# Paired attention blocks and per-slot fill counts in a two-block transformer kernel

**Trace summary.** How to read it: one execution, slowest core, us unless ns; L and a number is a source line. 1 busy time by engine, 2 the same in 40 slices (tenths; PEclk the granted TensorE clock), 3 DMA queues, 4 the chain that set the end, 5 groups by cost and what they waited for, 6 DMA issues and landing times.

```text
span 2716.4 us, 35911 instructions
## 1 busy us (share of the span) xinstructions
PE 2622.1 (97%) x12876; PEld 2127.0 (78%) x12876; DVE 1154.7 (43%) x2091; ACT 1001.0 (37%) x1602; POOL 1036.7 (38%) x442
## 2 busy tenths in 40 slices
PE   6999998999999999999999999999999999999998
PEld 4788887777777688888888888888666667888887
DVE  6544226675444214654413644123444456422212
ACT  4222236353444444322333332223554335322221
POOL 0444452233333245344454444452221224444443
PEclk9999998999999899899999999999999999999999
DMA  6555431122222223355532554332111222223232
GB/s 259 204 194 196 132 117 50 55 69 73 86 84 81 81 94 138 106 194 196 186 124 70 178 190 158 101 124 100 47 46 57 84 71 95 84 93 100 93 108 94
DMA packets 78570, 313.31 MB, mean 115 GB/s; under 512 B 9072, under 2 KB 11888, under 8 KB 69008
## 3 DMA queue, kind: packets, MB, share of 16 engines
q1 hardware_dynamic: 65520, 238.22, 26.6%
q10 hardware_dynamic: 12960, 73.86, 7.6%
HBM read 309.91 MB, written 2.13 MB: 115 GB/s over the span
## 4 chain that ended last, share of the span: by engine, by line
PE 84%; DVE 7%; issue 5%; ACT 3%; POOL 0%; DMA 0%; DVEq 0%; ACTq 0%; SPq 0%; POOLq 0%
PE bank L1735 23%; PE bank L1737 23%; PE bank L1736 23%; PE bank L1776 2%; PE bank L1777 2%; PE bank L1778 2%; PE pair L1946 1%; PE pair L2012 1%; PE bank L2022 1%; PE bank L2030 1%; PE bank L2166 1%; DVE h_lo L1170 1%; DVE lev L1395 1%; DVE lev L1394 1%; PE bank L2150 1%
## 5 line engine op out<-in xcount | busy, mean ns | idle before, releaser
L536 POOL TENSOR_TENSOR w_lo<-raw,w_hi 128x1024 fp32r<-128x1024 f32 x414 | 1018.8, 2463 | 1627.4 <-ACT w_hi L580 1566.2
L580 ACT ACTIVATE w_hi<-raw 128x1024 fp32r<-128x1024 f32 x420 | 444.0, 1059 | 1115.7 <-PE bank L1737 1088.9
L1735 PE MATMUL bank<-h_hi,w_hi 128*128 128x512 f32 x2064 | 833.6, 404 | 5.5 <-POOL w_lo L536 4.0
L1737 PE MATMUL bank<-h_hi,w_lo 128*128 128x512 f32 x2064 | 807.5, 391 | 0.0
L1736 PE MATMUL bank<-h_lo,w_hi 128*128 128x512 f32 x2064 | 806.1, 391 | 0.0
L1735 PEld LDWEIGHTS bank<-h_hi,w_hi 128*128 128x128 f32 x2064 | 389.9, 189 | 98.7 <-issue 17.1
L1737 PEld LDWEIGHTS bank<-h_hi,w_lo 128*128 128x128 f32 x2064 | 388.6, 188 | 83.3
L1736 PEld LDWEIGHTS bank<-h_lo,w_hi 128*128 128x128 f32 x2064 | 389.5, 189 | 77.0 <-issue 4.1
L1735 PE MATMUL bank<-act_hi,w_hi 128*128 128x512 f32 x616 | 239.6, 389 | 0.0
L1736 PE MATMUL bank<-act_lo,w_hi 128*128 128x512 f32 x616 | 239.6, 389 | 0.0
L1737 PE MATMUL bank<-act_hi,w_lo 128*128 128x512 f32 x616 | 239.6, 389 | 0.0
(11 more groups left out here) (391 smaller groups left out, 3047.1 us busy)
## 6 DMA issues: line engine op xcount, KB each, us to landing
raw<-slabs_dram SPq DMA_DIRECT2D x420, 512.0 KB, 3.5
adaw<-ada_dram ACTq DMA_DIRECT2D x62, 1024.0 KB, 7.0
ada<-ada_dram SPq DMA_DIRECT2D x8, 1024.0 KB, 20.3
x<-xt_dram SPq DMA_DIRECT2D x4, 512.0 KB, 8.6
adaw<-ada_dram SPq DMA_DIRECT2D x2, 1024.0 KB, 24.4
fneg<-fneg_scratch ACTq DMA_DIRECT2D x4, 512.0 KB, 3.7
sq<-fneg_scratch ACTq DMA_DIRECT2D x4, 512.0 KB, 3.4
w<-w_dram SPq DMA_DIRECT2D x1, 2048.0 KB, 8.0
```

Source lines behind the costliest of these rows:

```text
L536: nc.gpsimd.tensor_tensor(wl[s][:], raw[s][:], wh[s][:], ALU.subtract).then_inc(lo_done, 1)
L580: nc.scalar.activation(wh[s][:], raw[s][:], ACT.Copy).then_inc(hi_done, 1)
L1735: MM(out, wh[s][:, k], a, start=first and j == 0, stop=False)
L1737: ins = MM(out, wl[s][:, k], a, start=False, stop=end and j == len(tiles) - 1)
```

**Old kernel.**

| | before |
|---|---|
| median of three runs | 2719.94 us (2714.86 to 2720.46) |
| profiled execution, its own time | 2718.3 us |
| profiled execution, span of the core | 2716.4 us |
| TensorE (PE) busy | 2622.1 us, 97% |
| VectorE (DVE) busy | 1154.7 us, 43% |
| ScalarE (ACT) busy | 1001.0 us, 37% |
| GpSimd (POOL) busy | 1036.7 us, 38% |
| mean granted TensorE clock | 0.983 |
| chain that ended last | PE 84%, DVE 7%, issue 5%, ACT 3% |

**Reference program.**

```python
# FoX, every head:       s = q k^T / 8 + F_t - F_s, causal;   o = softmax(s) v
# GLA, every head:       S_t = diag(a_t) S_{t-1} + k_t v_t^T;  o_t = q_t S_t
# NSA, every head:
p_c = masked_softmax(einsum(qb, kc), m_c) * any(m_c)          # 31 compressed keys
o   = g0 * (p_c @ vc) + g1 * softmax(selected) @ v_slc + g2 * softmax(window) @ v_win
```

**Modification.** In FoX and NSA the two heads of a query block go together: both masked copies, then both scalings, and on TensorE the transposes of both heads right after the scores of the next block, where they stood a step apart. The tiles of slabs ahead of each block come from tables of counts. The last FoX pair, the last NSA pair and the last GLA head also take tiles of slabs that used to follow them (two slabs each). The compressed keys of two heads go through one softmax in a tile twice as long, padded from 31 to 32 keys, so that four transposes and one product serve both heads. In GLA, VectorE does the products of four levels ahead of the first masked copy and the others between the copies, and the gating of a head moves into the next head. In NSA's preparation the first query slab is multiplied around the compression's second matmuls. ScalarE follows in the same order.

```diff
-NSA_LINKS = 28
+NSA_LINKS = 22
+FOX_FILL = (3, 5, 6, 6, 7, 5)
+FOX_FILL_LAST = (3, 3, 4, 4, 4, 2)
+NSA_FILL = (2, 3, 4, 4, 4, 3, 2, 3, 4, 3)
+NSA_FILL_LAST = (3, 4, 4, 4, 5, 3, 3, 3, 4, 2)
...
+                def product(l):
+                    b = LEVELS[l]
...
-                for l, b in enumerate(LEVELS):
...
+                for l in range(4):
+                    product(l)
+                if i:
+                    gla_gated(m - 6, i - 1)
...
+                    if l + 4 < len(LEVELS):
+                        product(l + 4)
+                    if l == 1 and i:
+                        gla_low(i - 1)
+                    if l == 3:
+                        across()
+                    if l == 4:
+                        values()
+                    if then and l >= 4:
                         next(then, None)
...
+                dve.wait_ge(n_cs, i + 1)
+                dve.wait_ge(n_ct, i)
+                for a in range(2):
+                    ins = V.tensor_tensor(cb[:].rearrange("p (t a) j -> p t a j", a=2)[:, :, a, 0:NC],
+                                          (SC2, TP)[a][:, 0:32 * TT].rearrange("p (t j) -> p t j", j=32)[:, :, 0:NC], cmask[:], ALU.add)
+                chain.link(ins)
+                chain.link(V.tensor_reduce(cm[:], valid, AX.X, ALU.max))
+                V.tensor_tensor(valid, valid, per_score(cm[:]), ALU.subtract).then_inc(n_cd, 1)
+                for b in range(8):
...
-                    gla_head(c + 1 + 6 * i, m + 1 + 6 * i, i, 0 if i == HG - 1 else 2)
+                    gla_head(c + 1 + 6 * i, m + 1 + 6 * i, i)
                 c, m = c + 1 + 6 * HG, m + 1 + 6 * HG
-                for u in range(3):
-                    bank_free(m + u)
-                    slab(c + u, acc[(m + u) % 2][:], *of(hh, hl))
+                bank_free(m + 2)
+                slab(c + 2, acc[m % 2][:], *of(hh, hl))
                 with pe.Fori(0, FP // 2 - 1) as i:
                     for u in range(2):
                         fox_pair(c, m, 2 * i + u, u, 4)
                 fox_pair(c, m, FP - 2, 0, 4)
-                fox_pair(c, m, FP - 1, 1, 1)
+                def beyond(c, m):
+                    yield from interleaved(c, m, 1)
+                    yield from interleaved(c + 1, m + 1, 1, h=oah, l=oal)
+                fox_pair(c, m, FP - 1, 1, 1, FOX_FILL_LAST, beyond(c + 4 * FP, m + 4 * FP))
                 c, m = c + 4 * FP, m + 4 * FP
-                with pe.Fori(0, KT // 2) as i:
+                bank_free(m + 2)
+                slab(c + 2, acc[m % 2][:], *of(hh, hl))
+                bank_free(m + 3)
+                slab(c + 3, acc[(m + 1) % 2][:], *of(oah, oal))
+                with pe.Fori(1, KT // 2) as i:
...
-                    if l == 3:
+                    if l == 6:
...
-                filler = interleaved(c + 6, m + 6, ahead)
+                filler = interleaved(c + 6, m + 6, 2)
...
-                for _ in range(10):
-                    next(filler, None)
+                for _ in range(10 if i < HG - 1 else 4):
+                    next(filler)
...
-                for _ in range(3):
-                    next(filler, None)
-            def interleaved(c, m, count, per=0, i=0):
...
-            def fox_pair(c, m, i, u, slabs):
...
+            def fox_pair(c, m, i, u, slabs, fills=FOX_FILL, beyond=()):
+                filler = chained(interleaved(c + 3, m + 3, slabs, 4, i), beyond)
+                def fill(n):
+                    for _ in range(n):
+                        next(filler, None)
+                def turned(a, t):
+                    j = 2 * t + a
+                    pe.wait_ge(f_p, 8 * i + j + 1)
+                    if j >= 2:
+                        pe.wait_ge(f_te, 8 * i + j - 1)
+                    for k in range(t + 1):
+                        ins = nc.tensor.transpose(TB[a][:, P * k:P * (k + 1)], pb[:, j % 4, P * k:P * (k + 1)], ident[:])
+                    ins.then_inc(f_t, 1)
                 tile_evacuated(pe, m, 4, i)
                 tile_evacuated(pe, m + 1, 4, i)
-                for n in range(8 + 2 + 2):
-                    for _ in range(3):
-                        next(filler, None)
-                    if n == 1:
-                        tile_evacuated(pe, m + 2, 4, i)
-                        for t in range(TT):
-                            ins = nc.tensor.transpose(SC2[:, P * t:P * (t + 1)], fv[:, P * t:P * (t + 1)], ident[:])
-                        ins.then_inc(f_vT, 1)
-                    if n < 8 and n % 2 == 0:
-                        t = n // 2
+                for t in range(TT + 1):
+                    fill(fills[t])
+                    if t < TT:
                         w = P * (t + 1)
-                        if n >= 2:
-                            pe.wait_ge(f_sm, 8 * i + n)
+                        if t:
+                            pe.wait_ge(f_sm, 8 * i + 2 * t)
                         for z, (q, k) in enumerate(((fqh, fkh), (fqh, fkl), (fql, fkh))):
                             for a in range(2):
                                 h = slice(64 * a, 64 * (a + 1))
                                 ins = MM(SC[a][:, 0:w], q[h, u, P * t:w], k[h, u, 0:w], start=z == 0, stop=z == 2)
                                 if z == 2:
                                     ins.then_inc(f_s, 1)
-                    if 2 <= n < 10:
-                        j = n - 2
-                        t = j // 2
-                        pe.wait_ge(f_p, 8 * i + j + 1)
-                        if j >= 2:
-                            pe.wait_ge(f_te, 8 * i + j - 1)
-                        for k in range(t + 1):
-                            ins = nc.tensor.transpose(TB[j % 2][:, P * k:P * (k + 1)], pb[:, j % 4, P * k:P * (k + 1)], ident[:])
-                        ins.then_inc(f_t, 1)
-                    if n == 11:
-                        pe.wait_ge(f_te, 8 * i + 8)
-                        pe.wait_ge(f_vtok, i + 1)
-                        pe.wait_ge(f_lo, i)
+                    if t:
+                        for a in range(2):
+                            turned(a, t - 1)
+                    else:
+                        tile_evacuated(pe, m + 2, 4, i)
                         for k in range(TT):
-                            for a in range(2):
-                                ins = MM(OV[64 * a:64 * (a + 1), P * k:T], fvtok[:, k, 64 * a:64 * (a + 1)], pt[:, a, k, P * k:T],
-                                         start=k == 0, stop=k == TT - 1, skip_group_check=True)
-                        ins.then_inc(f_o, 1)
+                            ins = nc.tensor.transpose(SC2[:, P * k:P * (k + 1)], fv[:, P * k:P * (k + 1)], ident[:])
+                        ins.then_inc(f_vT, 1)
+                fill(fills[TT + 1])
+                pe.wait_ge(f_te, 8 * i + 8)
+                pe.wait_ge(f_vtok, i + 1)
+                pe.wait_ge(f_lo, i)
+                for k in range(TT):
+                    for a in range(2):
+                        ins = MM(OV[64 * a:64 * (a + 1), P * k:T], fvtok[:, k, 64 * a:64 * (a + 1)], pt[:, a, k, P * k:T],
+                                 start=k == 0, stop=k == TT - 1, skip_group_check=True)
+                ins.then_inc(f_o, 1)
+                fill(KT)
...
+                bank_free(m + 7)
+                slab(c + 7, acc[(m + 7) % 2][:], *of(hh, hl), tiles=range(4), end=False, signal=None)
...
-                nsa_pair(c, m, NP - 1, 3)
+                nsa_pair(c, m, NP - 1, 3, NSA_FILL_LAST, interleaved(c + 4 * NP, m + 4 * NP, 2))
                 c, m = c + 4 * NP, m + 4 * NP
-                for u in range(3):
-                    bank_free(m + u)
-                    slab(c + u, acc[(m + u) % 2][:], *of(hh, hl))
-                    if u == 1:
-                        ret_values(m, 0)
...
+            def nsa_pair(c, m, i, slabs, fills=NSA_FILL, beyond=()):
+                filler = chained(interleaved(c + 1, m + 1, slabs, 4, i), beyond)
...
+                for b in range(8 + 1):
+                    fill(fills[b])
...
                         tile_evacuated(pe, m, 4, i)
-                        cmp_scores(0)
-                    if n < 16 and n % 2 == 0:
-                        t = (n // 2) % 4
+                        for t in range(TT):
+                            for a in range(2):
+                                ins = MM((SC2, TP)[a][:, 32 * t:32 * t + NC], nq[half(a), P * t:P * (t + 1)], kct[half(a), 0:NC], start=True, stop=True)
+                        ins.then_inc(n_cs, 1)
...
+                    if b == 5:
+                        values(0)
+                    if b == 2:
+                        pe.wait_ge(n_cp, i + 1)
+                    if b:
+                        for a in range(2):
+                            turned(a, b - 1)
+                    if b == 2:
+                        for t in range(TT):
+                            ins = nc.tensor.transpose(SC2[0:64, P * t:P * (t + 1)], cb[:, 2 * t:2 * t + 2].rearrange("p a j -> p (a j)"),
```

(180 more changed lines are left out.)

220 lines of the change are left out of this document (91 added, 129 removed).

**Effect.** Run time went down by 2.3%.

| | before | after |
|---|---|---|
| median | 2718.74 us (2714.86 to 2720.46) | 2653.92 us (2653.33 to 2655.70) |
| ratio, with its 95% interval | 1 | 0.9765 (0.9748 to 0.9782) |
| span of the profiled execution | 2716.4 us | 2652.6 us |
| TensorE busy | 2622.1 us | 2584.3 us |
| span less TensorE busy | 94.3 us | 68.3 us |

A forecast was written before the change was run, and what follows sets the result against it. The prediction took TensorE to bound the kernel where the change acts. Its terms, 8 (FoX tail) + 5 (NSA tail) + 7 (NSA pairs) + 8 (GLA) = 28 us, gave 2692 us, with a range of 2668 to 2716.

The forecast's parts named there:

- TensorE waits 16.0 us for masked copies: GLA: copies that start after four products, and two slabs in the last head, should win 8 of 16.0 us.
- 8 of 11.6 us forecast: FoX tail: two slabs moved into the last pair's gaps should win 8 of the 11.6 us lost there.
- 5 forecast for the tail: NSA tail: five slabs in the last pair should win 5 of the 6.5 us lost there.
- TensorE hardly waits, so I give nothing: Regular FoX pairs: TensorE hardly waits within them, so no gain was forecast.
- the premise that only waits, the lower clock and multiplications can be won: Whole change: TensorE is always busy in plain slabs; only its waiting, lower-clock time or multiplying less can be won.
- should win 1.7 a pair: NSA pairs: one softmax for two heads, fewer transposes and one product win 1.7 us a pair, 7 in all four.
- The strongest way to the other side: Both heads' chain outlasts its slab tiles by 0.9 us in 64 block steps: 58 us back, 2750 us; slower: 0.10.

**Why the prediction was wrong.**

The direction was right, faster because TensorE stops waiting in the mixers, but every term was too small: 28 us forecast, 64.8 measured. The main cause of the gain is that TensorE's waits in GLA, FoX and NSA went, and with them most of the lower clock in the same stretches. Over five stretches that make up 60.6 us of the gain, TensorE's idle time fell from 40.4 to 11.5 us, that is by 28.9, and its busy time by the other 31.7. The granted clock rose from 0.97 in GLA, 0.93 at FoX's end, 0.99 in the NSA pairs and 0.98 at NSA's end to 0.99 in GLA and 1.00 in the others; the share short of 1, times the length, fell from 22.9 to 2.4 us. So at most some 20 of the 31.7 us are the clock's: this estimate rests on two digits and also counts idle time at the lower clock. At least 11 us are less work and fewer breaks. Four groups of edits, each put back alone, cost 19.3 us (the slabs that follow), 16.7 (the heads a step apart), 13.7 (VectorE's order in GLA) and 8.7 (compressed keys per head). They overlap, so that their sum, 58.4 of 64.8, is no exact split.

- **GLA: half of the waits was booked, and no lower clock.** The step "TensorE waits 16.0 us for masked copies", of which the change "should win 8", was sized too small: these waits fell by 13.4 us, to 2.6, and GLA gave 15.0. With VectorE's former order put back there, TensorE idled 7.3 us more than in the changed kernel (15.3 instead of 8.0) and the stretch took 13.2 us more, at a clock of 0.95 instead of 0.99. The clock has two levels, 1.2 and 2.4 GHz, and the lower one held for a part of the stretches with long waits, also after the waiting was over: the last FoX pair's value product took 4.5 us before and 2.3 after. The Trainium skill, "TensorE: Matmul & The Clock Gate", Part 1, says that the array runs at half its clock after idling; the trace agrees, 0.93 at FoX's end where TensorE idled 5.8 of 116 us, and 1.00 where it idled none. Not all idle time brought it: with the heads a step apart, three NSA pairs idled 4.2 of 124 us and stayed at 1.00.
- **The reason given for GLA was half of it.** The prediction named copies that start after four products, and two slabs in the last head. The slabs are worth 4.8 us. With all products put back ahead of the copies the kernel took 1.7 us more, with only the gating put back at the end of its head 2.9 us less, neither clear of noise. What the prediction missed is that the change also takes the gating and its low part away from the head's end, where VectorE did them before it came to any product of the next head. In the changed kernel VectorE stood idle for 10.4 us ahead of the second head's first copy; with the products alone put back 0.7 us were left of that, with the gating alone 2.7, and only with both put back did it come too late and 13.7 us return.
- **FoX's end: 8 of 11.6 us forecast, 12.6 measured.** The last FoX pair had one slab to fill TensorE's waits, and two slabs moved into it should win back a part. The loss was sized well from the pair's length and its slow product, but only two thirds were booked. The moved slabs won 8.3 us, as forecast; 4.3 are left for the new order of the last pair, and 2.0 of them came back when only the heads' order was undone.
- **NSA's end: 5 forecast for the tail and 1.7 for the pair in it, 12.1 measured.** Here too two slabs moved into the last pair's waits. With these slabs put back behind the last product 7.2 us came back, with the heads a step apart 4.8.
- **Regular FoX pairs: "TensorE hardly waits, so I give nothing" failed.** A pair got 0.6 us shorter, and was back at its former length when the heads were put a step apart. Only 0.2 us of it was waiting, as the prediction read rightly; the other 0.45 was lost with TensorE busy, at full clock and on the same matmuls. So the premise that only waits, the lower clock and multiplications can be won fell too. The reading that fits is that a break in the stream of slab matmuls costs some 0.1 us (0.45 us for five breaks, 0.86 for eight in an NSA pair).
- **NSA pairs: "should win 1.7 a pair" failed; 5.2 were won.** The prediction took what an NSA pair needs beside its slabs, 24.3 us, set the attention of two FoX pairs (19.0 us) as its floor and counted on a part of the 5.3 us above it, the work and waits of the compressed keys. The floor itself sank, to 17.8 us by the same sum. The heads' order gave 2.2 us, the compressed keys' work 1.8, and 4.0 came back with both put back, a pair of 44.5 us; 1.3 us stay open, as one softmax for two heads was not undone alone. Three pairs gave 17.2 us where 5 were forecast for three.

The strongest way to the other side, both heads' chain outlasting its slab tiles by 0.9 us in each block, did not come about: TensorE's busy time fills the changed FoX and NSA pairs from end to end.

**What to carry to other kernels.**

On an engine that is 97% busy, a wait is not priced by its length alone: look at the clock of the same stretch, and at the breaks that don't show as idle time. Where a new order moves two things off one engine's path, undo them together as well as singly; two costs that hide in the same slack look worthless one at a time. The end of a pipelined loop, where its filler runs out, is worth its own row: work that follows can be pulled into those gaps.

**What the runs showed of the hardware.**

- A break in a stream of slab matmuls for a few transposes or scores cost about 0.1 us of TensorE time that the profile counts as busy. This is an estimate from 0.45 us for five more breaks in a FoX pair and 0.86 for eight in an NSA pair, both at a clock of 1.00. The same forty transposes took 7.5 us in sixteen groups and 6.2 in eight.
- After waits in a stretch the same 16 matmuls of a value product took 4.5 us instead of 2.3 (last FoX pair, in the kernel before and with the slabs put behind it).
- VectorE's gating, two multiplications of 128x512, took 3.23 us at the end of GLA's first head before and 1.28 us inside the second head after. Before, a subtraction of GpSimd on 128x1024 ran at the same time, as the rows show; after, none was under way from 502.6 to 508 us, where the gating stands, and the overlap falls on a product (1.82 us instead of 0.41). The Trainium skill, "SBUF — State Buffer" (SBUF: two separate sides), says that VectorE and GpSimd share a pair of ports, held exclusively, and that a VectorE operation with two SBUF inputs blocks there against a GpSimd operation that reads SBUF; these rows agree, 3.23 against 1.28 us.

```profile
500.96 2.41 POOL L536 TENSOR_TENSOR w_lo<-raw,w_hi 128x1024 fp32r<-128x1024 f32 x1 [3.69 <-ACT w_hi L580]
...
501.29 3.23 DVE L1432 TENSOR_TENSOR og<-og,sr 128x512 f32<-128x512 f32 x2
```
